# Products in three parts instead of four, earlier loads of x, own tiles ended half a tile earlier, and a separate bank for the gate, in an eight-core hybrid layer (HGRN2, RWKV-7, FFN)

## The chip, the cores and the metric

The kernel runs on the 8 cores of one Trainium2 chip. Cores 0 to 3 are one die, 4 to 7 the other. The metric is the device time of the slowest core, in microseconds (us). A profiled execution gives a trace of one core, here core 6, the slowest; its times count from the first instruction of the span.

Engines: PE is TensorE, DVE VectorE, ACT ScalarE, POOL GpSimd, and SP the engine whose queue issues the DMAs. L12 is line 12 of the kernel.

## The reference

One layer of an encoder over 2048 tokens of width 1024, float32, batch 1.

```
h = rmsnorm(x, norm1_w);  proj = h @ w_in
q, f_logit, i, g = four parts of 512 columns            (HGRN2)
r, k, v (512 each), dw, da (64), dg (128)               (RWKV-7, after token shift and mix)
HGRN2, 4 heads of 128x128:  S_t = diag(f_t) S_{t-1} + (1-f_t) i_t^T ;  o_t = S_t^T q_t
   chunkwise, chunks of 64: scores, decays from a running sum, states
RWKV-7, 8 heads of 64x64:
   w = decay from tanh(dw) @ w2 ;  a = sigmoid(a0 + da @ a2) ;  g = sigmoid(dg) @ g2
   kk = k*k_k / |k*k_k| per head ;  k = k (1 + (a-1) k_a)
   S = S diag(w) - (S kk)(a kk)^T + v k^T ;  y = S r
   y normalised per head, + bonus (r.k.r_k) v, times g
x = x + concat(o_hg, o_rw) @ w_out
x = x + (silu(h2 @ w1) * (h2 @ w3)) @ w2 ;  out = rmsnorm(x)
```

The recurrences run over all tokens in order; everything behind them is computed token by token.

## The kernel before

No core talks to another. Each computes the projections that feed the states (dw and da, k, v, f, i) and both recurrences over all 2048 tokens. Outputs are needed only for its own 256 tokens, which lie last in its order: r, q, g and dg, the products with the state, the output projection and the FFN are done for these alone.

**Blocks, steps, tiles.** `recur()` walks 4 blocks b of 512 tokens, each in 4 units p of 128 channels: 16 project steps s. In each step come the products of one unit's weight tiles k, v, f and i; the first unit of a block has the tile dwda (dw and da together) ahead of them. A tile of weights is 1024x128. `product()` multiplies it with the normalised rows, `three_passes` (L73 to L75) taking high and low parts of both operands: 8 slices of k by 3 passes are 24 matmuls of 128x512. The mixing of the recurrences works on 16 tiles of 128 tokens, two chunks each, and follows LEAD = 6 steps behind: in the loop over n = -6 to 15, project step s = n + 6 and mix tile n are done together, with some parts of tiles n+1 and n+2 (scores, the inversion of the triangular matrices of RWKV-7). Tiles 14 and 15 (FIRST = 14) are the core's own; their mix steps have more slots. Weight tiles of the core's own tokens (dg, r0 to r3, then q and g of 4 units, 13 tiles, 256 or 258 columns) are multiplied in n = 10, 11 and 12. After the recurrences follows `feed()`, from 905 us on.

**Slots.** What sets the order is a written list. A mix step has named slots (`STEADY`, `OPENING`, `HEAD`, `FULL`); a project step has its own (`first`, k0 to k3, v0 to v3, and so on, one for each fourth of a product), and `slots()` spreads the one over the other. Each engine walks all slots with its own `project_slot` and `mix_slot`. PE does the mix slot first and then the project slots that belong to it; ACT, DVE and SP do it the other way round. Every engine works its queue strictly in this order and waits on semaphores for what others make. Names of mix slots: `turn` transposes keys, `sc0` and `sc1` form the scores of two chunks, `y2` to `y32` and `z2` to `z32` the levels of the inversion, `r0`, `u0`, `n0` and `r1`, `u1`, `n1` the two chunks' state work.

**Small products.** In v0 PE multiplies the decay operand (L950, L951), in v2 the one for a (L955, L956), in f0 the sums of squares per head; each stands ahead of its part of the product (L961 ff). L1082 is ACT's exponential and logarithm, L1057 its copies out of PSUM, L63 and L68 the split of an operand in its high and low part, on ACT and DVE. L1417, L1421 to L1423 are DVE's copies that make the operands of the next score and inversion matmuls.

**x.** The next block's x comes in four transfers of two slices each (`X_LOADS`, issued by SP), is squared on ACT (`X_SQUARES`, L1105), added on POOL (`X_ADDS`, L1825) and scaled on DVE (`X_SCALES`); each list gives unit and slot. SP first brings the weight loads up to date (`loads_up_to`, L557, two tiles ahead), then issues stores and x. The mix operands are loaded back from HBM (L626 to L630 for a and for bk_ch), after the stores of the step that made them.

**Own tiles.** `own_begun(w-1)` and `own_ended(w-2)` on ACT and DVE stand at the slot of tile w: they read the PSUM bank of the product, and PE's `bank_free(w - 2)` in `product()` waits for that. Two slots `end0` and `end1` close the list. In n=14 and 15 PE writes the gate product in bank RU, which the state matmuls use too, so r0 of a tile waits until the gated product (`gy`, L1402) of the tile before has read it.

## Time and profile before

| | |
|---|---|
| median of 3 runs | 1140.3 us (1137.99 to 1165.04) |
| profiled execution | 1139.29 us |
| its span (core 6) | 1137.6 us; the 8 cores 1117.0 to 1137.6 |
| PE busy | 1028.3 us, 90% |
| PE weight loads | 821.3 us, 72%, beside the matmuls |
| DVE busy | 761.3 us, 67% |
| ACT busy | 588.4 us, 52% |
| POOL busy | 179.0 us, 16% |
| mean granted clock of TensorE, core 6 | 0.964 |
| HBM | 120.48 MB read, 28.44 MB written, 131 GB/s |

Busy time is the time in which an engine has at least one instruction in work. Ends of matmuls are modelled, and a matmul of the trace lasts longer than the distance to the next one's start, so costs on PE are read from starts. The granted clock is 1.00 at 2.4 GHz and 0.50 at 1.2 GHz. Stages on core 6: preparation to 38 us; block 0 without mixing to 150; blocks 1 to 3 with mixing to 663; step n=9 to 709; the own tiles to 830; the last two mix tiles to 905; then output projection and FFN.

### The profile page before, as it was taken

How to read it: one execution, taken by the hardware profiler on the slowest of the kernel's cores; microseconds unless marked ns; L12 is line 12 of the kernel's file. 1: busy time of each engine (PE TensorE's matmuls, PEld its weight loads, DVE VectorE, ACT ScalarE, POOL GpSimd, SP SyncE). 2: the span in 40 equal slices, each digit the busy share in tenths (PEclk: the TensorE clock that was granted, in tenths of full speed). 3: DMA queues.
4: the chain of work that ended last, by engine and by line, in shares of the span. 5: the costliest groups of instructions: out<-in, count | busy, mean ns of one | idle time of the engine just before them, and what ended most of it. 6: DMA issues, size and time to landing. Idle time of an engine off the chain costs nothing. (4 is left out here: it accounts for less than half of the span.)

```text
span 1137.6 us, 29292 instructions; the slowest of 8 cores (1117.0 to 1137.6 us)
## 1 busy us (share of the span) xinstructions
PE 1028.3 (90%) x12272; PEld 821.3 (72%) x12272; DVE 761.3 (67%) x1185; ACT 588.4 (52%) x1066; POOL 179.0 (16%) x246
## 2 busy tenths in 40 slices
PE   6887969989989999998999997888778998999997
PEld 6665757777766777776677775887777886888885
DVE  5656868779776787887768766674675453454453
ACT  4655656655555665655656655344443344244332
POOL 8423112123011133120202201000011100000000
PEclk9889989999989999999999999998898998999999
DMA  6355445944344545334344444555332296545510
GB/s 149 102 139 148 130 121 140 220 125 129 88 136 109 141 129 158 108 89 134 100 143 121 112 131 136 120 148 136 88 89 76 67 269 220 192 151 212 207 52 37
DMA packets 222322, 150.82 MB, mean 133 GB/s; under 512 B 29040, under 2 KB 212848, under 8 KB 222192
## 3 DMA queue, kind: packets, MB, share of 16 engines
q1 hardware_dynamic: 222192, 148.95, 47.0%
q8 instruction: 98, 1.61, 0.6%
q14 instruction: 32, 0.26, 0.1%
HBM read 120.48 MB, written 28.44 MB: 131 GB/s over the span
## 5 line engine op out<-in xcount | busy, mean ns | idle before, releaser
L73 PE MATMUL r_bank<-rows_hi,r_w_hi 128*128 128x512 f32 (+2 forms) x648 | 274.7, 424 | 19.5 <-ACT rows_hi L63 5.3
L75 PE MATMUL r_bank<-rows_hi,r_w_lo 128*128 128x512 f32 (+2 forms) x648 | 249.6, 385 | 0.0
L74 PE MATMUL r_bank<-rows_lo,r_w_hi 128*128 128x512 f32 (+2 forms) x648 | 249.3, 385 | 0.0
L73 PEld LDWEIGHTS r_bank<-rows_hi,r_w_hi 128*128 128x128 f32 x648 | 127.1, 196 | 53.3 <-issue 20.9
L75 PEld LDWEIGHTS r_bank<-rows_hi,r_w_lo 128*128 128x128 f32 x648 | 127.1, 196 | 24.1
L74 PEld LDWEIGHTS r_bank<-rows_lo,r_w_hi 128*128 128x128 f32 x648 | 127.8, 197 | 21.2 <-issue 4.5
L68 DVE TENSOR_TENSOR r_w_lo<-rows_raw,r_w_hi 128x1024 fp32r<-128x1024 f32 x81 | 105.1, 1297 | 45.8 <-ACT r_w_hi L63 45.6
L1057 ACT ACTIVATE r_ys<-r_bank 128x256 f32<-128x256 f32 x160 | 51.9, 376 | 83.5 <-PE r_bank L698 83.5
L63 ACT ACTIVATE r_w_hi<-rows_raw 128x1024 fp32r<-128x1024 f32 x81 | 85.5, 1056 | 5.7 <-DMA rows_raw<-in_w_in_dram 5.7
L73 PE MATMUL f_bank<-f_up_hi,f_hT_hi 128*128 128x512 f32 x176 | 71.6, 407 | 0.3 <-DVE f_hT_lo L68 0.3
L75 PE MATMUL f_bank<-f_up_hi,f_hT_lo 128*128 128x512 f32 x176 | 69.6, 395 | 0.0
L74 PE MATMUL f_bank<-f_up_lo,f_hT_hi 128*128 128x512 f32 x176 | 69.4, 394 | 0.0
L698 PEld LDWEIGHTS r_bank<-r_ts,r_at 64*64 64x64 f32 x2560 | 46.6, 137 | 28.9 <-issue 20.8
L1057 ACT ACTIVATE r_uv<-r_bank 64x256 f32<-64x256 f32 x128 | 48.4, 378 | 35.6 <-PE r_bank L698 22.9
L1417 DVE COPY_PREDICATED r_ts<-r_lmt,r_bank 128x256 f32<-128x256 int32 x128 | 49.4, 438 | 25.7 <-PE r_bank L698 25.7
L63 ACT ACTIVATE f_mid_hi<-f_bank 128x256 fp32r<-128x256 f32 x22 | 8.3, 384 | 109.5 <-PE f_bank L2129 109.5
L1086 ACT ACTIVATE r_t_e<-r_t_e,prm 128x512 f32<-128x512 f32 x48 | 34.6, 722 | 54.7 <-DVE r_t_e L1482 54.4
L698 PE MATMUL r_bank<-r_ts,r_at 64*64 64x64 f32 x2560 | 57.4, 227 | 5.5 <-DVE r_ts L1423 4.1
L68 DVE TENSOR_TENSOR f_up_lo<-f_up_raw,f_up_hi 128x4096 fp32r<-128x4096 f32 x11 | 48.7, 4426 | 14.9 <-ACT f_up_hi L63 14.9
L68 DVE TENSOR_TENSOR f_mid_lo<-f_bank,f_mid_hi 128x256 fp32r<-128x256 f32 x22 | 9.3, 424 | 67.6 <-ACT f_mid_hi L63 67.6
L1859 POOL COPY r_carry<-r_m_k 128x1 f32<-128x1 f32 x20 | 3.8, 188 | 306.8 <-ACT r_m_k L1092 304.7
L1474 DVE SCALAR_TENSOR_TENSOR r_t_k<-r_bank,prm,r_m_k 128x512 f32<-128x512 f32 x20 | 15.0, 750 | 41.5 <-ACT r_m_k L1092 41.1
(286 smaller groups left out, 2121.4 us busy)
## 6 DMA issues: line engine op xcount, KB each, us to landing
rows_raw<-in_w_in_dram SPq DMA_DIRECT2D x81, 512.0 KB, 4.8
f_up_raw<-in_ffn_w_dram SPq DMA_DIRECT2D x22, 1024.0 KB, 7.5
channels<-in_x_t_dram SPq DMA_DIRECT2D x16, 512.0 KB, 7.8
s_rw<-r_out_bk SPq DMA_DIRECT2D x16, 512.0 KB, 6.1
r_hg_ch<-s_hg SPq DMA_DIRECT2D x16, 512.0 KB, 6.1
rows_raw<-in_ffn_w_dram SPq DMA_DIRECT2D x6, 1024.0 KB, 10.5
f_dn_raw<-in_ffn_w_dram SPq DMA_DIRECT2D x5, 1024.0 KB, 10.4
s_rw<-r_out_v SPq DMA_DIRECT2D x16, 256.0 KB, 4.4
```

Of the source, the lines that this page charges most:

```text
L63: return eng.activation(hi, raw, ACT.Copy)
L68: return eng.tensor_tensor(lo, raw, hi.bitcast(F32), ALU.subtract)
L73: eng.matmul(out, lhs[0], rhs[0], start=first, stop=False)
L74: eng.matmul(out, lhs[0], rhs[1], start=False, stop=False)
L75: return eng.matmul(out, lhs[1], rhs[0], start=False, stop=last)
L698: return pe.matmul(out, lhs, rhs, start=start, stop=stop, skip_group_check=True)
L1057: act.activation(dst, src, ACT.Copy, scale=scale).then_inc(s.sem, s.one(name))
L1086: act.activation(e, e, ACT.Ln, bias=column(prm, COL["one"])).then_inc(s.sem, s.one(ln))
L1417: dve.copy_predicated(ts[n % 2][:, half[g]], block_of_pairs, zbank(l, g)).then_inc(inv_dve(g, l).sem, inv_dve(g, l).one(f"T{l}"))
L1474: dve.scalar_tensor_tensor(out=dst, in0=src, scalar=column(prm, COL["omm"] + c), in1=mm_, op0=ALU.mult, op1=ALU.add).then_inc(s.sem, s.one ...
L1859: pool.tensor_copy(column(carry, c), mm_[:, BLOCK:BLOCK + 1]).then_inc(own.sem, own.one(after))
```

## The change

- A product of k, v, f or i is cut after 3, 6 and 8 slices of k; the fourth part is empty. dwda keeps its four parts, and so does i of the last unit of blocks 0 to 2, whose parts feed the normalisation sums.
- The products of k, v, f and i come first in their slot; the small products of v0, v2 and f0 stand behind the part.
- x is loaded, squared and added in other slots, and the additions are DVE's, no longer POOL's. The split of the next k tile moves to slot n3 in the first step of a block.
- SP issues stores and loads of x ahead of weight loads.
- Each own tile has two slots, its name and its name'; `own_begun(w-1)` stands at the first, `own_ended(w-1)` at the second. n=10 takes the order `HEAD`.
- The gate is written to bank 0. The waits of r0 for `gy` go; the gate waits for it. The negated r of own tiles goes to another buffer (`out["v"]`).
- DVE's wait for the masks comes one step earlier; the closing matmuls without use write bank 1.

```diff
-    X_LOADS = ((0, "f0"), (0, "i2"), (1, "v0"), (1, "i2"))
-    X_SQUARES = ((0, "i2"), (1, "k1"), (1, "i2"), (2, "k3"))
-    X_ADDS = ((), (1, "v1"), (2, "k1"), (2, "v1"))
+    X_LOADS = ((0, "v0"), (0, "f1"), (0, "i2"), (1, "k2"))
+    X_SQUARES = ((0, "i3"), (1, "k3"), (1, "f3"), (2, "k3"))
+    X_ADDS = ((), (1, "v2"), (2, "k2"), (2, "v2"))
     own_names = [(kind + str(p)).replace("dg0", "dg") for _, kind, p, _ in tiles[W0:]]
-    own_names += ["end0", "end1"]
-    OWN_CUT = (0, 5, 10, 15)
+    own_names += ["end0"]
+    own_ends = [name + "'" for name in own_names]
+    OWN_CUT = (0, 5, 10, 14)
...
-        own = own_names[OWN_CUT[s - STEPS]:OWN_CUT[s - STEPS + 1]]
-        return ["first", "store"] + own if s == STEPS else own
+        own = [q for name in own_names[OWN_CUT[s - STEPS]:OWN_CUT[s - STEPS + 1]] for q in (name, name + "'")]
+        return ["first", own[0], "store"] + own[1:] if s == STEPS else own
...
-        if name == "first" and s > 0:
+        if name == ("n3" if p == 0 else "first") and s > 0:
...
-        if n == -2:
+        if n in (-2, FIRST - 4):
             return HEAD
...  (SP)
-                loads_up_to(due[0])
-                if split_at(s, name) >= 0:
-                    due[0] = split_at(s, name) + SLOTS
-                if s >= STEPS and name in own_names and own_names.index(name) >= 2:
-                    own_store(W0 + own_names.index(name) - 2)
+                if name in own_ends[1:]:
+                    own_store(W0 + own_ends.index(name) - 1)
...  (the x load and the stores, unchanged, stand here)
+                loads_up_to(due[0])
+                if split_at(s, name) >= 0:
+                    due[0] = split_at(s, name) + SLOTS
...  (PE, product)
-                for k in range(KT * part // parts, KT * (part + 1) // parts):
+                thirds = parts == 4 and kind in "kvfi" and not (kind == "i" and u == UNITS - 1 and b < LAST)
+                cut = (0, 3, 6, KT, KT) if thirds else [KT * i // parts for i in range(parts + 1)]
+                if cut[part] == KT:
+                    return
+                for k in range(cut[part], cut[part + 1]):
...  (PE, project_slot: this now stands ahead of the small products)
+                if name[0] in "kvfi" and name != "first":
+                    product(b, name[0], p, int(name[1]), 4)
...  (PE, the gate, in the slot g0)
                     pe.wait_ge(loaded_o, 48)
-                    pe.wait_ge(BDVE.sem, BDVE.at(n, "a1"))
-                    mm(bank[RU][:, :], sdg, g2[:, :]).then_inc(OBPE.sem, OBPE.one("gate"))
+                    for g in range(2):
+                        pe.wait_ge(GDVE[g].sem, GDVE[g].at(NT - 1, "T8"))
+                    pe.wait_ge(OBDVE.sem, OBDVE.at(o(n) - 1, "gy"))
+                    mm(bank[0][:, :], sdg, g2[:, :]).then_inc(OBPE.sem, OBPE.one("gate"))
...  (ACT and DVE, own tiles)
-                    if name in own_names:
-                        w = W0 + own_names.index(name)
-                        if w - 2 >= W0:
-                            own_ended(w - 2)
-                        if W0 <= w - 1 < NW:
-                            own_begun(w - 1)
+                    if name in own_names[1:]:
+                        own_begun(W0 + own_names.index(name) - 1)
+                    elif name in own_ends[1:]:
+                        own_ended(W0 + own_ends.index(name) - 1)
...  (ACT, r0; PE's wait in the state product of chunk 0 goes likewise)
-                    if is_own(n - 1):
-                        act.wait_ge(OBDVE.sem, OBDVE.at(o(n - 1), "gy"))
-                    copy(rneg[:, half[0]], b8[RU][:, 0:U], BACT, "R0", -1.0)
+                    copy(minus_r(n)[:, half[0]], b8[RU][:, 0:U], BACT, "R0", -1.0)
...  (DVE; the same function goes from POOL)
+            def add_squares(b, j):
+                dve.wait_ge(NSQ.sem, NSQ.at(b, f"s{j}"))
+                tt(sums[:, :, :], sums[:, :, :], squares[:, :, :], ALU.add, NADD, f"a{j}")
+                if j == PAIRS - 1:
+                    dve.wait_ge(NADD.sem, NADD.at(b, f"a{j}"))
+                    tt(sums[:, 0], sums[:, 0], sums[:, 1], ALU.add, NADD, "a")
```

## Rows read from the trace of the kernel before

**Rows 1.** The cores, with span and mean granted clock

```profile
core 6: 1137.6 us, clock 0.964
```

**Rows 2.** Busy us by stretch: stretch, length, PE, PEld, DVE, ACT, POOL, clock, DMA

```profile
38.00:150.00 112.00, 97.47 (x382) 76.40 (x383) 76.69 (x89) 67.30 (x107) 30.59 (x36) 0.92 0.51 131
...
473.00:663.00 190.00, 182.45 (x2687) 138.72 (x2686) 144.24 (x258) 115.00 (x237) 28.99 (x41) 1.00 0.42 117
...
709.00:830.00 121.00, 100.75 (x2107) 93.33 (x2111) 76.14 (x164) 49.88 (x117) 5.11 (x7) 0.91 0.50 127
```

**Rows 3.** The same view of two short stretches around waits

```profile
39.00:45.83 6.83, 6.17 (x15) 4.85 (x16) 5.11 (x7) 4.01 (x6) 0.72 (x2) 0.50 0.40 130
429.50:436.00 6.50, 4.92 (x83) 4.39 (x84) 4.81 (x10) 5.20 (x13) 0.00 (x0) 1.00 0.36 86
```

**Rows 4.** What PE waited for: total us, times, longest

```profile
PE r_bank L698 <- DMA r_bk_ch<-s_rw: 10.5, 2, 5.9
PE r_bank L955 <- ACT r_t_e L1082: 9.2, 2, 5.0
PE r_bank L950 <- issue: 8.2, 3, 2.8
PE r_bank L698 <- DVE r_ts L1417: 6.7, 6, 2.4
...
PE r_bank L950 <- DVE r_hst L1453: 2.7, 2, 1.4
```

**Rows 5.** Timeline of ACT, block 0: start, us, engine, line, operation [idle before, releaser]

```profile
71.39 1.06 ACT L1105 ACTIVATE r_squares<-channels 128x1024 f32<-128x1024 f32 x1 [6.54 <-DMA channels<-in_x_t_dram]
...
103.47 1.06 ACT L1105 ACTIVATE r_squares<-channels 128x1024 f32<-128x1024 f32 x1 [5.28 <-DMA channels<-in_x_t_dram]
```

**Rows 6.** Timeline of the DMA queue (SPq) there

```profile
61.74 0.71 SPq L555 DMA_DIRECT2D channels<-in_x_t_dram  x1
```

**Rows 7.** Timeline of all engines, step n=7

```profile
601.89 0.66 ACT L1057 ACTIVATE r_ys<-r_bank 128x256 f32<-128x256 f32 x2 [1.12 <-PE r_bank L698]
...
603.85 0.75 DVE L1638 SCALAR_TENSOR_TENSOR r_t_kk<-r_t_k,prm,r_t_ln 128x512 f32<-128x512 f32 x1 [1.68 <-ACT r_t_ln L1082]
...
616.64 0.69 PE L698 MATMUL r_bank<-r_al,r_bk_ch 64*64 64x64 f32 x32
```

**Rows 8.** Timeline of DVE and POOL around an addition

```profile
445.10 3.24 POOL L1825 TENSOR_TENSOR r_sums<-r_sums,r_squares 128x1024 f32<-128x1024 f32 x1
...
446.02 0.41 DVE L1402 TENSOR_TENSOR r_nst<-r_nst,r_bank 128x256 f32<-128x256 f32 x1
...
446.47 2.16 DVE L1402 TENSOR_TENSOR r_nst<-r_nst,r_keep_L 128x256 f32<-128x256 f32 x1
```

**Rows 9.** Timeline of PE at three groups of small matmuls

```profile
313.42 0.40 PE L75 MATMUL r_bank<-rows_hi,r_w_lo 128*128 128x512 f32 x1
...
315.17 0.39 PE L74 MATMUL r_bank<-rows_lo,r_w_hi 128*128 128x512 f32 x1
...
370.15 0.40 PE L75 MATMUL r_bank<-rows_hi,r_w_lo 128*128 128x512 f32 x1
...
371.42 0.39 PE L74 MATMUL r_bank<-rows_lo,r_w_hi 128*128 128x512 f32 x1
...
598.61 0.40 PE L75 MATMUL r_bank<-rows_hi,r_w_lo 128*128 128x512 f32 x1
...
599.89 0.39 PE L74 MATMUL r_bank<-rows_lo,r_w_hi 128*128 128x512 f32 x1
```

**Rows 10.** Timeline in the own tiles, DMA queue and PE

```profile
726.97 0.65 SPq L564 DMA_DIRECT2D rows_raw<-in_w_in_dram  x1
...
737.31 0.36 PE L73 MATMUL r_bank<-rows_hi,r_w_hi 128*128 128x258 f32 x1 [2.45 <-DVE r_w_lo L68]
...
775.20 0.35 PE L73 MATMUL r_bank<-rows_hi,r_w_hi 128*128 128x256 f32 x1 [1.77 <-ACT r_w_hi L63]
```

**Rows 11.** Timeline of PE, r0 of the last tile

```profile
878.20 1.12 PE L698 MATMUL r_bank<-r_uv,r_sc 64*64 64x64 f32 x16 [4.06 <-DVE channels L1402]
```

More of the change, by code:

```diff
@@ L386, in recur @@
         ry = sb("ry", [P, U, 2, 64])
-        rneg = ry[:, :, :, :].rearrange("p a b c -> p (a b) c")
+        rneg = [ry[:, :, :, :].rearrange("p a b c -> p (a b) c"), out["v"][:, :].rearrange("p (a c) -> p a c", c=64)]
         bon = sb("bon", [P, H])
@@ L819, in B_u @@
                     for q in range(2):
-                        last = mm(b8[RU][ROWS[q ^ c], U + u], pb[n % 3][ROWS[q], c * U + u], rneg[ROWS[q], c * U + u])
+                        last = mm(b8[RU][ROWS[q ^ c], U + u], pb[n % 3][ROWS[q], c * U + u], minus_r(n)[ROWS[q], c * U + u])
                 last.then_inc(BPE.sem, BPE.one(f"u{c}"))
@@ L912, in product @@
                     bank_free(w - 2)
-                for k in range(KT * part // parts, KT * (part + 1) // parts):
+                thirds = parts == 4 and kind in "kvfi" and not (kind == "i" and u == UNITS - 1 and b < LAST)
[3 more added lines that the diff above has]
+                for k in range(cut[part], cut[part + 1]):
                     last = three_passes(pe, prod(w)[:, first:BLOCK], (wt[w % SLOTS][0][:, k], wt[w % SLOTS][1][:, k]),
                                         (hT[0][:, k, first:BLOCK], hT[1][:, k, first:BLOCK]), k == 0, k == KT - 1)
-                if part == parts - 1:
+                if cut[part + 1] == KT:
                     last.then_inc(PROD.sem, PROD.one("w"))
@@ L963, in project_slot @@
                     pe.matmul(SMALL[:, :], headsum[:, :], t["kk"][:, :], start=True, stop=True).then_inc(RPE.sem, RPE.one("ss"))
-                if name[0] in "kvfi" and name != "first":
-                    product(b, name[0], p, int(name[1]), 4)
             def mix_slot(n, name):
@@ L1047, in _ @@
             for _ in range(34):
-                mm(bank[0][:, 0:P], ones[:, :], ident[:, :])
+                mm(bank[1][:, 0:P], ones[:, :], ident[:, :])
         @block.scalar
@@ L1345, in mix_slot @@
                     act.wait_ge(BPE.sem, BPE.at(n, "r1"))
-                    copy(rneg[:, half[1]], b8[RU][:, 0:U], BACT, "R1", -1.0)
+                    copy(minus_r(n)[:, half[1]], b8[RU][:, 0:U], BACT, "R1", -1.0)
                     if full:
@@ L1397, in _ @@
         def _(dve):
-            begin(dve, [rows.LO, NSC, NLO, LDVE, RDVE, HDVE, XDVE, YDVE, TDVE, ADVE, *GDVE, *CDVE, BDVE, HDVES, OBDVE])
+            begin(dve, [rows.LO, NADD, NSC, NLO, LDVE, RDVE, HDVE, XDVE, YDVE, TDVE, ADVE, *GDVE, *CDVE, BDVE, HDVES, OBDVE])
             ahead = [0]
@@ L1560, in project_slot @@
                 if s >= STEPS:
[L1561 to L1566 removed]
+                    if name in own_names[1:]:
+                        own_begun(W0 + own_names.index(name) - 1)
+                    elif name in own_ends[1:]:
+                        own_ended(W0 + own_ends.index(name) - 1)
                     weights_up_to(split_at(s, name))
                     return
+                if (p, name) in X_ADDS and b < LAST:
+                    add_squares(b + 1, X_ADDS.index((p, name)))
                 if (p, name) in X_SCALES and b < LAST:
@@ L1859, in back @@
                 pool.tensor_copy(column(carry, c), mm_[:, BLOCK:BLOCK + 1]).then_inc(own.sem, own.one(after))
-            def add_squares(b, j):
-                pool.wait_ge(NSQ.sem, NSQ.at(b, f"s{j}"))
-                tt(sums[:, :, :], sums[:, :, :], squares[:, :, :], ALU.add, NADD, f"a{j}")
-                pool.wait_ge(NADD.sem, NADD.at(b, f"a{j}"))
-                if j == PAIRS - 1:
-                    tt(sums[:, 0], sums[:, 0], sums[:, 1], ALU.add, NADD, "a")
             def project_slot(s, name):
@@ L1872, in project_slot @@
                 own = b == LAST
-                if (p, name) in X_ADDS and b < LAST:
-                    add_squares(b + 1, X_ADDS.index((p, name)))
                 if name == "first" and p == 0:
```

20 lines of the change are left out of this document (9 added, 11 removed).

## The prediction

> **What bounds the kernel now.** I began with the core list, since the time is that of the slowest core: core 6 spans 1137.6 us of an execution that took 1139.3, so 1.7 us lie around the span, and the median of the runs shown (1140.3) is 1.0 above this execution [rows 1]. The stretches come next. In the middle of the kernel TensorE (PE) has hardly a hole (182.5 of 190 us, clock 1.00), but in the first block it idles 14.5 of 112 us at a mean granted clock of 0.92, and in the own tiles 20 of 121 at 0.91 [rows 2]. A clock of 0.92 over 112 us means 18 us at the lower level, 1.2 GHz, and 0.91 over 121 means 22 us. The third view is such stretches alone: 39.00 to 45.83 had the clock at 0.50 with PE busy 6.2 us right behind a wait of 2.8, while 1.6 us without work in 429.5 to 436 left it at 1.00 [rows 3, 4]. So waits are paid twice here when they are long and once when they are short.
>
> The table of PE's waits says which to look at [rows 4]: the two of L955 (9.2 us), the three of L950 (8.2), the two for the transfer of bk_ch (10.5), and a dozen short ones of L698 for the recurrence's DVE work.
>
> **The change part by part.**
>
> *x sooner, block 0.* The squares (L1105) keep ScalarE (ACT) idle 6.54 and 5.28 us for a transfer of x [rows 5]; ACT's next work is the exponential that L955 needs, so PE waits 5.0 and 4.1 us [rows 4]. The transfer is issued by SP at 61.74 and lands 9.6 us later [rows 5, 6]. The change issues it two to four slots of the loop sooner and squares it one to three slots later; a slot holds six matmuls, 1.4 us at the full clock and 2.6 at half, so four to six slots cover 6.5 us. Both waits go: −9.2. SP's order changes too: two stores and the x issue, at 0.4 to 0.7 us each, now stand ahead of a weight load. That load runs two tiles ahead, so I count 0, and up to +1 if that lead is lost once.
>
> *Small products behind a part.* In block 0 the wait of L950 (2.81 us at 39.66) falls behind nine matmuls of 0.43 us each at the low clock, 3.8 us: −2.8. The shorter waits of this stretch are what is left of its idle time: 14.5, and 1.2 of the L950 wait that lies before 38 us, less the 12.0 named: 3.7, of which I take 3.0. Waits together −15.0, of 15.7.
>
> *Block 0's clock.* The low stretches hold PE work of about 15 us, which costs half of it, 7.5. Without their waits I take back 6.5. Against both stands the cadence of VectorE (DVE), busy 76.7 of 112 us already [rows 2]: it has a 94 us stretch to do this in and gets the additions below. I keep back 3.5. **Block 0: −15.0 −6.5 +3.5 = −18.**
>
> *Additions from POOL to DVE.* Three adds of 128x1024 and one of 128x512 per block, three times. A 128x256 add takes 0.41 on DVE, so a 128x1024 one at most 1.64 and the four together 5.7 us a block, spread over three slots [rows 8]. What goes: beside the POOL add at 445.10 (3.24 us) the same operation at 446.47 took 2.16 [rows 8], 1.75 too long. Bounds: a gain of 1.75 for each of three adds to a loss of 5.7 a block where DVE is on the path, and nothing where it isn't. I take 0, because gain and price of one add are then alike (1.75 and 1.64). The row shows a DVE operation held for most of a POOL add. The Trainium skill, "SBUF — State Buffer", section "SBUF: two separate sides", states it harder: DVE and GpSimd share one port pair as an exclusive lock and the loser fully blocks. By that rule, as an estimate, the move pays 1.75 us at up to nine places, 15 us at most, and the time would be near the first rival's below.
>
> *Three parts, not four.* Each tile's 24 matmuls stay. What changes is how often PE turns between the products and the small tiled matmuls. Row by row: between 598.61 and 599.89 lies one group of small matmuls, which costs 1.28 less two product intervals of 0.233 = 0.81; another alone 371.42 − 370.15 less the same = 0.80; the two side by side 315.17 − 313.42 less the same = 1.28 [rows 9]. So a turn that is saved is worth 0.33. The empty fourth part joins two pairs in each step: −0.68, over 12 steps −8.2. The other two waits of L950 (8.2 less 2.8) and the two of hst (2.7) fall behind a longer part: −6.9 of 8.1, since three slices (9 × 0.233 = 2.1 us) cover 2.1 of each L950 wait and both of hst. Mixing would win 15.1.
>
> But the chain takes it back. In step n=7 the y4 matmuls release ACT's copies at 601.89, behind which ACT makes the root that L1638 needs, on DVE at 603.85, which waited 1.68 for ACT; from there DVE's queue runs on to the transpose that sc0 of the next step needs, and PE starts that sc0 at 616.64, just in time: the row shows no idle ahead of it [rows 7]. That chain has no slack today. y4 now comes two slices of k later (6 × 0.233 = 1.40) less one saved turn: +1.06. So a step that this chain binds grows by 1.06 where it would have shrunk by 0.68, and gives back 1.74. Going through the steps, two (n=7, 8) are wholly bound and the others together worth five more (the waits of L698 for r_ts L1417 are there already in six places [rows 4]); 7.2 × 1.74 = 12.5. **Mixing: −15.1 +12.5 = −2.6.** To this I add 1.9: in one place (near 520 us) several short waits stand close together, and one stretch of half clock more, with some 4 of 6.8 us worked as in the row at 39.00 or fewer, costs about that [rows 3].
>
> *Own tiles.* The first wait is the transfer of bk_ch, 5.9 us of PE [rows 4]. The stores that feed it go ahead of the weight load in SP's queue, and this step's new order puts u0, y16 and a product of 24 narrow matmuls (0.12 us each [rows 10]: 2.9 us) ahead of sc0: −5.7, 0.2 stays. The third weight tile waited 2.45 us: its load went out at 726.97 only, behind four loads of the next tile's operands [rows 10], which wait for work of the recurrence; with a tile's slot split in two it should go ahead of them. Five waits like the one at 775.20 (1.77) add up to 6.4; they are for a PSUM bank that ACT and DVE still read, and the ends now come half a tile sooner [rows 10]. Together −8.8. Clock: the 22 us at the low level cost up to half of themselves, 10.4; with its waits gone I take back 4.5. Chain +1.1. That is −17.9, from which I hold back 30% of the 13.3 of the last two terms, because DVE (76.1 of 121) and the r_ts waits are there to be met next. **Own: −14.**
>
> *Gate in a bank of its own.* r0 of the last tile stands 4.06 us for the gated product of the tile before [rows 11]. Now it needs only its own scores; but ACT, which copies its result, is busy with the splits of rows to just that point, so I let 3.1 of the 4.06 go. The gate waits for gy itself, with slots to spare. **Tail: −3.1**; ends −4.1 and 0. The mask wait of DVE a step earlier meets masks long made; copying to another buffer and warming another bank change no instruction: 0.
>
> Sum: −18 −2.6 +1.9 −14 −3.1 = −35.8, on 1139.3: **1104 us**. Within 2% means 1117.5 to 1163, about what a measurement of this kernel can tell from no change.
>
> **Rivals.**
>
> *PE alone decides* (0.12). The chain has slack in other steps than 7 and 8 and the own tiles flow: −18 −15.1 −17.9 −3.1 = −54, **1085**. For it: PE is busy 96% of mixing [rows 2]. Against: the chain without slack [rows 7]. Beside it, the Trainium skill, "TensorEngine Tiling (Array Packing)", section "Key Properties": a change of tiling mode drains TensorE. By that rule alone mixing ends 8.2 sooner and the chain nowhere counts; the trace agrees with 0.33 us for one saved turn.
>
> *Gains go into the next waits* (0.24). Block 0 falls to DVE's and ACT's cadence (−10), each own tile to the recurrence (−7), mixing +3, tail −1.5: −15.5, **1124**.
>
> *x comes no sooner* (0.09), so that this part of the change doesn't do what it says. If SP reaches the load late because it stands at a store or a buffer ahead of it, L955 keeps waiting: −9.2 and most of the clock are not won, some 12: **1116**.
>
> *The joined waits pull the clock down: slower* (0.06). Each of 12 steps gets a wait of 1.74 at sc0. If each starts a 6.8 us stretch at 1.2 GHz, with some 6 us of work in it [rows 3], a step pays 1.74 + 3.0: 12 of them +57, less the 6.9 of L950 and hst: +50; with −35.1 of the other stages +15, **1154**. It decides (the sum passes zero) once 9 of the 12 steps do so. Against it: the 1.6 idle us of 429.5 to 436 left the clock at 1.00.
>
> The forecast has 0.49. Range: from the PE-bound case (1085, and 1083 with its bounds) to the hidden-gain case (1124, and 1126 with its own). **Faster** by over 2%: 0.49 × 0.95 + 0.12 + 0.24 × 0.25 + 0.09 × 0.5 = 0.69; **slower** by over 2%, the upper part of the last rival: 0.04; between: 0.27.
>
> **What would show it.** Block 0 (38 to the first mixing) 18 us shorter, no L955 wait over 1 us, clock above 0.97. In n=7 and 8 a wait of 1.5 to 2 us ahead of the bk_ch matmuls, and those steps 1 us longer. In the own tiles no bk_ch wait over 1 us, no bank wait, clock about 0.95. Only short waits at r0 of the last tile. I am wrong if L955 still waits for squares, if mixing shrinks by 10 (then the chain had slack), or if the clock falls in steps that hold 1.00 now.

## The result, and the profile after

The changed kernel takes 1105.95 us (median of 4 runs, 1104.67 to 1115.16), against 1140.34 for the kernel before beside it; the ratio is 0.972, with a 95% interval from 0.966 to 0.979. It is faster by 2.8%. The profiled execution took 1104.67 us, its slowest core spans 1103.0. I had forecast 1104. The number came out; several of its terms did not, and they happened to cancel. The rest of this document is about those.

The core list first (core, span, granted clock). Before, core 6 stood apart at 1137.6 with a clock of 0.964 [rows 1]; now it is among the fastest and core 5 is last:

```profile
core 5: 1103.0 us, clock 0.973
core 6: 1090.8 us, clock 0.980
```

Busy times by stretch of core 5 come next (stretch, length, then busy us of PE, PE's weight loads, DVE, ACT, POOL, then granted clock, DMA share, GB/s). They answer to [rows 2]:

```profile
38.00:135.00 97.00, 93.38 (x395) 73.00 (x393) 78.15 (x100) 70.91 (x113) 25.27 (x37) 1.00 0.56 158
135.00:147.00 12.00, 8.58 (x54) 6.22 (x55) 9.25 (x10) 6.16 (x9) 0.00 (x0) 0.72 0.71 163
...
448.00:633.00 185.00, 175.16 (x2596) 135.22 (x2594) 142.53 (x254) 110.67 (x227) 28.93 (x41) 0.99 0.43 119
...
679.00:790.00 111.00, 94.43 (x2028) 87.49 (x2026) 75.23 (x159) 50.64 (x119) 3.84 (x6) 0.94 0.55 142
```

In block 0 PE now idles 3.6 of 97 us at full clock, where it idled 14.5 of 112 at 0.92; the second line holds the wait that ends the block, 3.81 us. In mixing it idles more than before: 9.8 of 185 us, where it was 7.6 of 190. The table of PE's waits says for what (line, releaser, total us, times, longest):

```profile
PE r_bank L703 <- DVE r_ts L1426: 17.1, 18, 2.6
PE r_bank L703 <- ACT r_ys L1066: 7.4, 13, 1.4
PE r_bank L703 <- DVE r_ts L1432: 6.6, 4, 3.6
...
PE r_bank L703 <- DMA r_bk_ch<-s_rw: 2.7, 1, 2.7
...
PE r_bank L959 <- issue: 2.0, 3, 0.7
```

L703 is the small tiled matmul (L698 before), L1426 DVE's masked copy (L1417 before), L959 the decay product (L950 before). What [rows 4] had at the top is gone: L950 (8.2 us) is 2.0, L955 (9.2) is absent, bk_ch (10.5) is 2.7. The waits for the masked copy rose from 6.7 us in 6 places to 17.1 in 18.

To compare more kernels than one, I read the same moments from the trace of every core and take the median of the eight. "Block 0" runs from the first matmul of its first k product to the first of block 1's dwda product; the next stretches end with the y4 matmuls of steps n=-2, 2, 6 and 9; then r0 of n=10, n1 of n=12, n1 of n=13, n1 of n=15, the end. All in us:

| stretch | before, median | before, core 6 | after, median | after, core 5 | change of medians |
|---|---|---|---|---|---|
| start | 32.5 | 31.2 | 32.6 | 34.3 | +0.1 |
| block 0 | 117.3 | 121.7 | 102.8 | 102.9 | -14.5 |
| to y4 of n=-2 | 31.9 | 32.9 | 27.2 | 26.6 | -4.7 |
| to y4 of n=2 | 182.0 | 182.3 | 177.8 | 179.1 | -4.2 |
| to y4 of n=6 | 187.8 | 187.4 | 183.6 | 184.2 | -4.2 |
| to y4 of n=9 | 131.1 | 131.1 | 135.1 | 135.2 | +4.0 |
| to r0 of n=10 | 16.0 | 16.0 | 14.6 | 14.6 | -1.4 |
| own tiles, to n1 of n=12 | 112.0 | 118.6 | 105.8 | 105.4 | -6.2 |
| n=13 | 26.9 | 24.9 | 28.7 | 31.3 | +1.8 |
| n=14 and 15 | 47.4 | 47.2 | 46.0 | 46.4 | -1.4 |
| rest | 238.5 | 244.4 | 242.0 | 243.0 | +3.5 |

One of these marks moves with the change. In n=9 y4 stands behind four slices of its f product before and behind six after, 1.4 us of PE work. So the rows "to y4 of n=9" and "to r0 of n=10" have to be read together: +2.6, and -5.8 for mixing as a whole, from y4 of n=-2 to r0 of n=10 (516.9 and 511.1, the medians added up). In n=-2, 2 and 6 no slice of f stands ahead of y4 in either kernel.

### The profile page after: what moved, and what is told of

Same layout as the page of the kernel before. It is cut to its first block and busy times, and to the rows that moved or that the text cites. A ratio compares the mean times of both kernels' runs of the same rounds, so it can differ in the third digit from the quotient of the medians.

```text
span 1103.0 us, 29290 instructions; the slowest of 8 cores (1087.5 to 1103.0 us)
## 1 busy us (share of the span) xinstructions
PE 1015.1 (92%) x12272; PEld 819.3 (74%) x12272; DVE 755.6 (69%) x1197; ACT 590.7 (54%) x1066; POOL 147.6 (13%) x234
## 3 DMA queue, kind: packets, MB, share of 16 engines
q8 instruction: 98, 1.61, 0.6%
## 5 line engine op out<-in xcount | busy, mean ns | idle before, releaser
L73 PE MATMUL r_bank<-rows_hi,r_w_hi 128*128 128x512 f32 (+2 forms) x648 | 267.3, 412 | 13.1 <-DVE rows_lo L68 6.3
L74 PE MATMUL r_bank<-rows_lo,r_w_hi 128*128 128x512 f32 (+2 forms) x648 | 246.4, 380 | 0.0
L75 PE MATMUL r_bank<-rows_hi,r_w_lo 128*128 128x512 f32 (+2 forms) x648 | 246.3, 380 | 0.0
L75 PEld LDWEIGHTS r_bank<-rows_hi,r_w_lo 128*128 128x128 f32 x648 | 124.8, 193 | 23.7
L74 PEld LDWEIGHTS r_bank<-rows_lo,r_w_hi 128*128 128x128 f32 x648 | 125.5, 194 | 18.0 <-issue 1.4
L68 DVE TENSOR_TENSOR r_w_lo<-rows_raw,r_w_hi 128x1024 fp32r<-128x1024 f32 x81 | 100.2, 1237 | 34.0 <-ACT r_w_hi L63 33.6
L703 PEld LDWEIGHTS r_bank<-r_ts,r_at 64*64 64x64 f32 x2560 | 45.8, 135 | 36.5 <-issue 19.8
L703 PE MATMUL r_bank<-r_ts,r_at 64*64 64x64 f32 x2560 | 56.1, 225 | 13.0 <-DVE r_ts L1432 6.6
L1426 DVE COPY_PREDICATED r_ts<-r_lmt,r_bank 128x256 f32<-128x256 int32 x128 | 49.4, 439 | 22.2 <-PE r_bank L703 22.1
L1095 ACT ACTIVATE r_t_e<-r_t_e,prm 128x512 f32<-128x512 f32 x48 | 34.9, 727 | 51.1 <-DVE r_t_e L1491 50.9
L1066 ACT ACTIVATE r_uv<-r_bank 64x256 f32<-64x256 f32 x128 | 48.4, 378 | 25.5 <-PE r_bank L703 17.1
L703 PEld LDWEIGHTS r_bank<-r_ys,r_pb 64*64 64x64 f32 x1536 | 27.8, 136 | 22.4 <-issue 13.1
## 6 DMA issues: line engine op xcount, KB each, us to landing
f_dn_raw<-in_ffn_w_dram SPq DMA_DIRECT2D x5, 1024.0 KB, 10.2
```

Of the source, the lines that this page charges most:

```text
L68: return eng.tensor_tensor(lo, raw, hi.bitcast(F32), ALU.subtract)
L73: eng.matmul(out, lhs[0], rhs[0], start=first, stop=False)
L74: eng.matmul(out, lhs[0], rhs[1], start=False, stop=False)
L75: return eng.matmul(out, lhs[1], rhs[0], start=False, stop=last)
L703: return pe.matmul(out, lhs, rhs, start=start, stop=stop, skip_group_check=True)
L1066: act.activation(dst, src, ACT.Copy, scale=scale).then_inc(s.sem, s.one(name))
```

## The experiments

All but one are edits of the changed kernel, whose median is 1106. The kernel before took 1136 to 1137 on the chips that ran them, 3 us less than beside the result, so where a few us matter I go by the stretches. Where a core's own tiles are the same code (experiments 1 to 3, 5, 7, 11 and 12), own tiles and n=13 together took 133.0 to 136.4 us, so differences under some 2 us there tell nothing. None leaves out work of the computation.

### 1. Four parts again

```diff
-                thirds = parts == 4 and kind in "kvfi" and not (kind == "i" and u == UNITS - 1 and b < LAST)
+                thirds = False
```

> The changed kernel with its products cut in four parts again; small products stay behind a part, everything else stays. Theory (a chain from y4 through ACT's copies, L1280, L1654 and DVE's queue to sc0 binds the steps): y4 comes 1.06 us sooner, so steps n=7 and 8 shrink from 43.2 to 42.35 us and the waits of 1.46 us ahead of sc0 there go; the joins it loses cost 0.68 a step elsewhere. The total comes out within 4 us of the changed kernel (1102 to 1110). Rival (PE alone decides): each of 12 steps grows by 0.68, total +8 us (1114), no step shrinks.

It took 1097.35 us, 8.6 less than the changed kernel (5.5 if the 3 us between the chips are taken off). Timeline of PE, the sc0 matmuls of two steps in a row, first the changed kernel:

```profile
590.50 0.69 PE L703 MATMUL r_bank<-r_al,r_bk_ch 64*64 64x64 f32 x32 [1.47 <-DVE r_ts L1426]
...
633.73 0.69 PE L703 MATMUL r_bank<-r_al,r_bk_ch 64*64 64x64 f32 x32 [1.46 <-DVE r_ts L1426]
```

Then with four parts:

```profile
582.43 0.69 PE L703 MATMUL r_bank<-r_al,r_bk_ch 64*64 64x64 f32 x32
...
624.77 0.69 PE L703 MATMUL r_bank<-r_al,r_bk_ch 64*64 64x64 f32 x32
```

A step is 43.23 us and 42.34: 0.89 less with four parts, and the wait of 1.47 is gone. That is the length it had before, and 0.17 from the 1.06 I had worked out. From y4 of n=-2 to r0 of n=10 the medians add up to 511.1 us with three parts and 501.8 with four. The cut in three, which gives the change its name, costs 9.2 us there; it gives back 1.9 us in n=-2. Four parts also cover less of the decay product's wait (1.31 us instead of 0.65 in n=2), so the chain by itself costs somewhat more than that. The sign of the theory is right, its size is not: I expected the totals within 4 us of each other. The rival, by which PE alone decides, is out: it wanted a slower kernel.

### 2. The f product cut after 2, 4 and 8

```diff
-                cut = (0, 3, 6, KT, KT) if thirds else [KT * i // parts for i in range(parts + 1)]
+                cut = ((0, 2, 4, KT, KT) if kind == "f" else (0, 3, 6, KT, KT)) if thirds else [...]
```

> The changed kernel with the f product alone cut after 2, 4 and 8 slices of k instead of 3, 6 and 8: as many turns of PE as before, y4 two slices (1.4 us) sooner. Theory (chain): L1280 then no longer stands behind the copies of y4 but behind DVE's L1651, 1.15 us sooner; the waits ahead of sc0 (1.77, 0.67, 1.32, 0.68, 1.47, 1.46 us on the profiled core) shrink by up to 1.15 each, steps n=7 and 8 take 42.1 us instead of 43.2, total about -6 us (1100). Rival (the order of PE's work decides, or DVE's queue behind L1654 is held by something else): no change, 1106.

1086.09 us, 20 less than the changed kernel (17 if the 3 us between the chips are taken off), where I had expected 6. Timeline of ACT and DVE in n=7, first the changed kernel, then this one:

```profile
574.49 0.68 DVE L1651 TENSOR_SCALAR r_t_ln<-r_bank 128x512 f32<-128x512 f32 x1
...
576.34 0.64 ACT L1280 ACTIVATE r_t_ln<-r_t_ln 128x512 f32<-128x512 f32 x1
...
577.76 0.75 DVE L1654 SCALAR_TENSOR_TENSOR r_t_kk<-r_t_k,prm,r_t_ln 128x512 f32<-128x512 f32 x1 [2.60 <-ACT r_t_ln L1091]
```

```profile
557.96 0.68 DVE L1651 TENSOR_SCALAR r_t_ln<-r_bank 128x512 f32<-128x512 f32 x1
...
558.67 0.63 ACT L1280 ACTIVATE r_t_ln<-r_t_ln 128x512 f32<-128x512 f32 x1
...
560.10 0.75 DVE L1654 SCALAR_TENSOR_TENSOR r_t_kk<-r_t_k,prm,r_t_ln 128x512 f32<-128x512 f32 x1 [1.46 <-ACT r_t_ln L1091]
```

DVE waits 1.46 us for the root instead of 2.60. L1280 now starts 0.03 us after L1651 ends, so the copies of y4 no longer hold it up; L1651 does. The sc0 matmuls follow:

```profile
572.81 0.69 PE L703 MATMUL r_bank<-r_al,r_bk_ch 64*64 64x64 f32 x32 [0.54 <-DVE r_ts L1426]
...
614.87 0.69 PE L703 MATMUL r_bank<-r_al,r_bk_ch 64*64 64x64 f32 x32 [0.54 <-DVE r_ts L1426]
```

42.06 us a step, against the 42.1 expected. PE turns as often, and DVE's wait fell by what the theory said. In a step like n=7 the edit moves y4 and u1 forward by two slices, and y32 and the product for the sums of squares, which L1651 reads, by one. The last of these could be a rival, but L1651 starts without a wait in both kernels, behind DVE's own queue, so it was not late for that product. What held L1280 in the changed kernel was y4's copies, and the chain is shown.

What I had wrong is how much it costs. From y4 of n=-2 to r0 of n=10 the medians add up to 496.5 us instead of 511.1, 14.6 less. PE's waits for L1426 tell most of it: 17.1 us in the changed kernel, and now

```profile
PE r_bank L703 <- DVE r_ts L1426: 6.2, 9, 1.8
```

I had counted six waits ahead of sc0; there are nine, and the three that I left out are among the longest (2.56, 1.61 and 1.75 us). The longest, in n=-1, has the clock at 0.50 behind it for 3.4 us on seven of the eight cores of the changed kernel, and on none with four parts or with this cut:

```profile
181.75 0.77 PE L703 MATMUL r_bank<-r_al,r_bk_ch 64*64 64x64 f32 x32 [2.56 <-DVE r_ts L1426]
```

Core 0, the one without it, takes 176.2 us to y4 of n=2, where the median takes 177.8. The waits for y and z levels in n=1 and n=5 were no part of my sum either: 0.83 us for L1426, which goes, and 1.10 for ACT's copies, of which 0.85 stays. By step, r0 to r0, the medians are (us):

| step | three parts | four parts | f after 2, 4, 8 | three less four |
|---|---|---|---|---|
| y4 of n=-2 to r0 of n=0 | 59.3 | 54.9 | 55.7 | +4.3 |
| n=0 and n=4, each | 43.1 | 43.2 | 42.3 | -0.1 |
| n=1 and n=5, each | 44.5 | 43.6 | 43.3 | +0.9 |
| n=2 | 52.2 | 52.0 | 51.1 | +0.2 |
| n=3 | 43.1 | 42.4 | 41.9 | +0.7 |
| n=6 | 53.1 | 52.1 | 51.0 | +1.0 |
| n=7 and n=8, each | 43.2 | 42.3 | 42.1 | +0.9 |
| n=9 | 41.5 | 41.8 | 40.9 | -0.4 |

### 3. x in its old slots

```diff
-    X_LOADS = ((0, "v0"), (0, "f1"), (0, "i2"), (1, "k2"))
+    X_LOADS = ((0, "f0"), (0, "i2"), (1, "v0"), (1, "i2"))
...  (squares and additions likewise)
```

> The changed kernel with loads, squares and additions of x in their old slots (additions stay on DVE, SP's order stays new). Theory: in block 0 ACT waits 5 to 6 us at two squares again and PE 4 to 5 us at the a product (L964), and the clock falls behind each: block 0 grows from 102.8 us by 9 to 14 us, the kernel to 1115 to 1120. Rival (SP's new order or the cover of the small products made the gain): block 0 grows by under 3 us.

Block 0 takes 109.8 us, 7.0 more where 9 to 14 were expected; the kernel 1107.64. Neither theory holds as written. The squares wait for x again, 3.55 and 4.47 us on ACT, but PE's wait at the a product does not return: that product now stands behind three slices, and what waits is the one for the sums of squares (L972) after it, 1.5 and 2.5 us.

### 4. The new slots of x alone, in the kernel before

```diff
-    X_LOADS = ((0, "f0"), (0, "i2"), (1, "v0"), (1, "i2"))
+    X_LOADS = ((0, "v0"), (0, "f1"), (0, "i2"), (1, "k2"))
...  (squares and additions likewise, additions on POOL)
```

> The kernel before with the new slots of x alone (loads, squares, additions; additions stay on POOL, products in four parts, small ones ahead of them). Undoing these slots in the changed kernel cost block 0 7.0 us of the 14.5 gained. Theory (the parts overlap: small products behind a part hide some of ACT's lateness, so either one alone does most): block 0 shrinks from 117.3 us by 9 to 12, the two waits at L955 fall under 1 us each, mixing stays. Rival (the parts add up): it shrinks by 7.

1122.25 us, block 0 108.7, so 8.6 less than before. That is between theory and rival (9 to 12, or 7), 0.4 short of the one and 1.6 above the other: the parts overlap, but by 1.6 us only (8.6 alone, 7.0 when undone). The two waits at L955 (9.2 us) are gone, ACT's squares at 64.99 and 91.72 wait for nothing, and PE waits 1.06 and 2.14 us at the next small product, L963, as in experiment 3.

### 5. The small products ahead of their part

```diff
-                if name[0] in "kvfi" and name != "first":
-                    product(b, name[0], p, int(name[1]), 4)
                 if name == "v0":
...  (the small products of v0, v2, f0)
+                if name[0] in "kvfi" and name != "first":
+                    product(b, name[0], p, int(name[1]), 4)
```

> The changed kernel with the small products of v0, v2 and f0 ahead of their part again (three parts, x early, all else as changed). Theory (the cover by three slices is the part of block 0's gain that the slots of x did not make, 7.5 of 14.5 us): block 0 grows from 102.8 to 108 to 111 us, with waits of 1 to 4 us at L959, L964 and L972, and in mixing w waits of 1 to 3 us come back once or twice a block, +6. Total +10 to +14. Rival (SP's order or the additions made it): block 0 under 104.

1116.33 us. Block 0 takes 105.2, only 2.4 more, so the expected size (5 to 8) is missed there. In mixing it costs more than expected: 0.9, 4.5 and 3.9 us in the stretches to y4 of n=-2, 2 and 6. The wait is in the profile (L957 is the decay product here):

```profile
PE r_bank L957 <- issue: 9.7, 4, 2.9
```

The [rows 4] wait of 8.2 us is back, and with it 11.7 us of the kernel.

### 6. Weight loads first in SP's queue

```diff
+                loads_up_to(due[0])
+                if split_at(s, name) >= 0:
+                    due[0] = split_at(s, name) + SLOTS
                 if name in own_ends[1:]:
...  (stores and loads of x)
-                loads_up_to(due[0])
...
```

> The changed kernel with SP's weight loads ahead of the stores and the loads of x again, as before the change. Theory: the first mix step read its bk_ch late (a wait of 4.62 us at 164.5 before) because the stores of step s=3 stood behind a weight load that waited for a split; so with the old order a wait of 3 to 5 us returns ahead of sc0 in n=-2 and the stretch from the first product of block 1 to y4 of n=-2 grows from 27.2 us to 30 to 32; block 0 (102.8 us) changes by under 1 and n=10 gets a bk_ch wait of 1 to 3 us. Total +4 to +8. Rival (the new order of slots and three parts removed that wait, not the queue): the stretch stays at 27, total unchanged.

1112.81 us over only 2 runs (1105.27 and 1120.36), so the total says little. The stretch to y4 of n=-2 takes 29.6 us instead of 27.2 (30 to 32 expected), and the profiled core has the wait again, in a smaller form:

```profile
147.62 0.84 PE L703 MATMUL r_bank<-r_al,r_bk_ch 64*64 64x64 f32 x32 [2.69 <-DMA r_bk_ch<-s_rw]
```

Block 0 stays at 102.8. Half of the gain of 4.7 us in this stretch is the queue's order. The wait at n=10 came as well, although a product stands ahead of sc0 there: on three of the eight cores, with 0.9 to 3.0 us, where no core of the changed kernel has one over 0.6.

```profile
690.90 1.13 PE L703 MATMUL r_bank<-r_al,r_bk_ch 64*64 64x64 f32 x32 [2.99 <-DMA r_bk_ch<-s_rw]
```

Before the change all eight had 4.6 to 7.9 us there, so the new order of slots covers most of it and SP's order the rest. Own tiles and n=13 were no longer for it (132.6 us).

### 7. The additions on POOL again

```diff
-            def add_squares(b, j):
-                dve.wait_ge(NSQ.sem, NSQ.at(b, f"s{j}"))
...
+            def add_squares(b, j):
+                pool.wait_ge(NSQ.sem, NSQ.at(b, f"s{j}"))
...  (the same two additions, called from POOL's project_slot)
```

> The changed kernel with the additions of squares on POOL again, in their new slots. Theory: DVE's operations beside a POOL add are held (0.41 becomes 2.16 in the kernel before), and in mixing DVE is on the chain that ends a step; the two blocks with mixing and additions each grow by 1 to 3 us (y4 of n=-2 to y4 of n=2: 177.8 us now; of n=2 to n=6: 183.6), total +2 to +6. Rival (an add costs DVE its own 1.3 us, as much as the hold): within 1 us.

1105.2 us in 2 runs; the total does not tell. The stretches do: block 0 takes 106.5, 3.7 more, and mixing 1.4 and 0.6 more. Timeline of DVE and POOL:

```profile
237.09 3.25 POOL L1832 TENSOR_TENSOR r_sums<-r_sums,r_squares 128x1024 f32<-128x1024 f32 x1
```

```profile
238.02 0.41 DVE L1411 TENSOR_TENSOR r_nst<-r_nst,r_bank 128x256 f32<-128x256 f32 x1
238.46 2.17 DVE L1411 TENSOR_TENSOR r_nst<-r_nst,r_keep_L 128x256 f32<-128x256 f32 x1
240.55 1.50 DVE L1491 TENSOR_SCALAR r_t_e<-r_t_e 128x512 f32<-128x512 f32 x1
```

The hold of [rows 8] returns to the hundredth (2.17, there 2.16). In the changed kernel the same operation at 237.14 takes 0.42, and the addition itself 1.22 on DVE. The held operation ends at 240.63, 0.29 us behind the end of the POOL add. The first operation, at 238.02, reads one operand from PSUM and is not held (0.41). In block 0 the hold is longer: a product of 128x512 at 78.32 takes 2.89 us instead of 0.68, and PE waits 2.01 us for the split behind it. By the Trainium skill, "SBUF — State Buffer", section "SBUF: two separate sides", DVE and GpSimd share a port pair as an exclusive lock, which a DVE operation with two SBUF inputs needs against a GpSimd one that reads SBUF; the trace agrees for these operations. The estimate by this rule allowed 15 us; 5.7 came.

### 8. The own tiles in single slots

```diff
-                    if name in own_names[1:]:
-                        own_begun(W0 + own_names.index(name) - 1)
-                    elif name in own_ends[1:]:
-                        own_ended(W0 + own_ends.index(name) - 1)
+                    if name in own_names:
+                        w = W0 + own_names.index(name)
+                        if w - 2 >= W0:
+                            own_ended(w - 2)
+                        if W0 <= w - 1 < NW:
+                            own_begun(w - 1)
```

> The changed kernel with the own tiles in single slots again (two ends at the close, an end read two tiles later), n=10 in its new order. Theory: the bank waits come back, five of 1.1 to 1.8 us, and part of the low clock; the own tiles (from r0 of n=10 to n1 of n=12) grow from 105.8 us by 4 to 8. Rival (the recurrence's DVE and ACT chain sets these steps, the bank waits only stand where another wait would): under 2 us.

1104.38 us, no slower than the changed kernel. The bank waits are back (PE's waits, line and releaser as above; L1495 and L1571 are DVE's ends of own tiles):

```profile
PE r_bank L73 <- DVE r_out_own_rh L1495: 2.4, 2, 1.2
...
PE r_bank L73 <- DVE r_out_own_rk L1571: 2.0, 2, 1.1
PE r_bank L73 <- ACT r_w_hi L63: 2.0, 2, 1.6
```

That is 6.4 us, the size that I had read before the change (the last row is for a split of weights, the others are for the bank). Yet the own tiles take 107.1 instead of 105.8 and n=13 27.5 instead of 28.7: together 134.6 and 134.5, where the theory wanted 4 to 8 more. The rival holds: these waits stood where the core would have waited anyway, to within the scatter of 2 us.

### 9. sc1 ahead of n0 in n=10

```diff
-    HEAD: turn r0 turn1 u0 y16 sc0 n0 sc1 z16 y2 ...
+    n=10: turn r0 turn1 u0 y16 sc0 sc1 n0 z16 y2 ...
```

> The changed kernel with sc1 ahead of n0 in the first step of the own tiles (n=10). Theory: the wait of 3.56 us at 693.6 is for DVE, whose queue holds the work of the dg tile (686.4 to 690.5) ahead of the operands that sc1 makes; with sc1 first it goes, and with it the low clock behind it: -3.5 and up to -1.7 more, 1101 to 1102.5. Rival (the transposes for the next inversion come as late anyway, or the dg tile's work then holds up something else): within 1 us of the changed kernel.

In the changed kernel the order of n=10 puts the dg tile's work on DVE ahead of the operands of y2, which DVE makes from sc0 and sc1. Timeline of DVE in the changed kernel, then of PE:

```profile
687.72 1.75 DVE L1541 RECIPROCAL r_own_s<-r_own_e 128x256 f32<-128x256 f32 x1
689.39 1.16 DVE L68 TENSOR_TENSOR r_w_lo<-rows_raw,r_w_hi 128x1024 fp32r<-128x1024 f32 x1
690.47 0.41 DVE L1411 TENSOR_TENSOR r_sc<-r_bank,mk 128x256 f32<-128x256 f32 x1
...
693.09 0.44 DVE L1432 STREAM_TRANSPOSE r_ts<-r_unit 64x256 f32<-64x256 f32 x1
```

```profile
693.58 0.69 PE L703 MATMUL r_bank<-r_ts,r_at 64*64 64x64 f32 x32 [3.56 <-DVE r_ts L1432]
```

With sc1 sooner, that wait goes and another comes, at r0's weight tile, whose split now stands behind the same work:

```profile
691.36 0.55 PE L73 MATMUL r_bank<-rows_hi,r_w_hi 128*128 128x258 f32 x1 [2.83 <-issue]
```

The own tiles take 105.0 instead of 105.8 and the kernel 1103.08, which is not told apart from 1106. The wait moved.

### 10. Splits first in n=10, and a product ahead of sc0 in n=12

```diff
+        if n in (-2, FIRST - 2):
+            return HEAD
...  (n=10 as in 9, f cut as in 2; ACT and DVE, project_slot)
+                    if s == STEPS:
+                        weights_up_to(split_at(s, name))
                     if name in own_names[1:]:
```

> Three edits on the changed kernel: the f product cut after 2, 4 and 8; in n=10 sc1 ahead of n0 and, in that project step, the split of the next weight tile ahead of the own tile's work on ACT and DVE; n=12 in the order of n=-2, so that a product stands ahead of sc0. Theory: the first gave 1086; with the split first the wait of 2.83 us at r0, which took the place of the 3.56 us one, goes (-3), and the bk_ch wait of 2.7 to 3.1 us in n=12 is covered (-3); 1080. Rival (the own steps are bound by DVE's sum of work, waits only move): 1085 to 1087.

1089.29 us, against 1086.09 for the cut of f alone on another chip. Own tiles and n=13 take 106.7 and 30.9, where the cut of f alone has 105.9 and 29.5. Again the rival, and a little worse than it: on the profiled core the wait of 3.56 us in n=10 has become several of 0.2 to 1.7, together no less; the wait for bk_ch in n=12 shrank from 3.1 to 1.9, and the next one there, for DVE's L1432, grew from 1.55 to 3.95.

### 11. The gate in the bank of the state matmuls

```diff
-                    mm(bank[0][:, :], sdg, g2[:, :]).then_inc(OBPE.sem, OBPE.one("gate"))
+                    mm(bank[RU][:, :], sdg, g2[:, :]).then_inc(OBPE.sem, OBPE.one("gate"))
...  (PE and ACT, r0)
+                    if is_own(n - 1):
+                        act.wait_ge(OBDVE.sem, OBDVE.at(o(n - 1), "gy"))
```

> The changed kernel with the gate in bank RU again and r0 of the last tile waiting for gy. Theory: the wait of 4 us ahead of r0 of n=15 comes back and the stretch from n1 of n=14 to n1 of n=15 grows from 22.9 us to 24.5 (its length before), +1.6. Rival (my prediction's size): +3.1.

1106.11 us. n1 of n=14 to n1 of n=15 takes 24.8 us instead of 22.9: 1.9 us, near the theory's 1.6. The wait is the one of [rows 11], to the hundredth:

```profile
847.21 1.08 PE L703 MATMUL r_bank<-r_uv,r_sc 64*64 64x64 f32 x15 [4.06 <-DVE channels L1413]
```

In the changed kernel PE waits 2.62 us at the next transposes instead, for ACT's r_ktok, which stands behind a split of 1.90 us (rows_hi, 128x2048):

```profile
844.86 1.90 ACT L63 ACTIVATE rows_hi<-rows_raw 128x2048 fp32r<-128x2048 f32 x1
...
846.66 0.58 ACT L1066 ACTIVATE r_ktok<-r_bank 128x512 f32<-128x512 f32 x1
...
847.30 0.66 PE L850 MATMUL r_bank<-ident,r_hg_ch 128*128 128x128 f32 x4 [2.62 <-ACT r_ktok L1066]
```

### 12. The f cut, and DVE's last product behind the operands of sc0

```diff
                 for name, ps in slots(n):
                     for q in ps:
-                        project_slot(n + LEAD, q)
+                        if q != "i3" or n < -2:
+                            project_slot(n + LEAD, q)
                     if n >= -2:
                         mix_slot(n, name)
+                        if "i3" in ps:
+                            project_slot(n + LEAD, "i3")
```

> The changed kernel with the f product cut after 2, 4 and 8 (1086 us) and, on DVE, the last product of a step (L1494, r_out_kt) behind the operands of the next sc0 instead of ahead of them. Theory: sc0 still waits 1.57, 1.77, 0.24, 0.39, 0.38, 0.54 and 0.54 us for L1426, ahead of which DVE spends 0.69 us on r_out_kt and in some steps waits 0.70 more for its factor; those waits shrink by up to 1.4 each, 4 to 5 us together, total 1082. Rival (PE or the y and z levels bind by now): within 1 us of 1086.

1081.06 us, ratio to the kernel before 0.950 (0.947 to 0.953): 5% faster than it, and 25 us less than the change (22 with the 3 us between the chips taken off). The steps:

```profile
569.68 0.69 PE L703 MATMUL r_bank<-r_al,r_bk_ch 64*64 64x64 f32 x32
...
611.18 0.69 PE L703 MATMUL r_bank<-r_al,r_bk_ch 64*64 64x64 f32 x32
```

41.50 us and no wait: in this step PE alone is left. (In n=1 and 2 PE still waits 0.85, 1.31 and 0.66 us.) That is 0.84 below the step with four parts, which had no wait either. Two saved turns are 0.66 of it, so here the joins pay; where the other 0.18 is from stays open.

## Why the prediction was right, and where it was not

**Block 0 (-18).** On core 6, from which it was worked out, it measured -18.8 (121.7 to 102.9); on the median core -14.5. All eight cores now take 102.7 to 102.9, while they spread from 112.4 to 121.7 before. That spread goes with the low clock: in this block it was at 0.50 for 6.8 us on the two shortest cores (112.4 and 115.1), 10.2 on the next (116.0), 13.6 on four (117.0 to 119.9) and 17.0 on core 6. Now no core has it there ahead of the wait that ends the block. Undoing parts one at a time costs 7.0 (slots of x), 3.7 (additions) and 2.4 (small products), 13.1 in sum. The 3.5 that I held back for DVE's cadence were not needed in full. One wait that I had not priced stands at the first product of block 1, 3.81 us for the split of x, where it was 1.77: part of what block 0 gained went into it. The clock is at 0.50 right behind it, as the first of these two stretches of core 5 shows (the view of [rows 3]); the second holds a wait of 1.75 us ahead of sc0, and its clock is 1.00:

```profile
137.87:144.70 6.83, 5.54 (x14) 3.86 (x13) 6.50 (x7) 4.06 (x6) 0.00 (x0) 0.50 0.79 166
545.00:552.00 7.00, 5.25 (x87) 4.54 (x86) 4.27 (x10) 5.72 (x15) 0.00 (x0) 1.00 0.22 66
```

**The first mix step (nothing).** [rows 4] had two waits for bk_ch, 10.5 us; I priced the 5.9 of n=10 and forgot the other 4.6, in n=-2. So that term was put at nothing without a reason. The stretch lost 4.7 us, 2.4 of them by SP's order. The wait is gone on core 5 and two others; five cores still have one of 0.9 to 2.5 us, where all eight had 1.8 to 4.6.

**Additions (0).** A gain of 3.7 in block 0 (part of its -14.5) and 2.0 in mixing. The bounds were stated; the value between them was taken by setting the addition's own time against the hold, but the hold had two victims (2.17 and 1.50) and the addition costs 1.22, not 1.64.

**Mixing (-2.6, with +1.9 for one low stretch).** Measured from y4 of n=-2 to r0 of n=10: -5.8. Its terms miss by more than their sum. The small products: -6.9 predicted, -8.4 to the two y4 marks and -9.3 with n=-2. Joins and chain together: +4.3 predicted, +9.2 measured. The joins' 8.2 has to be given back first, so the chain took 17.4, where the prediction had "7.2 × 1.74", 12.5. Against four parts (the table of experiment 2) that count was good from n=0 on: the ten steps grew by 5.0 us, which with their joins (6.8 us) is 11.8, or 6.8 × 1.74. In n=7 and 8 the place of the new wait (1.47 and 1.46 us for 1.5 to 2 forecast) and the growth (0.89 for 1.06) were nearly as written. The step that failed is that the first two, n=-2 and -1, got no bill of their own: they grew by 4.3. PE's waits there are 3.1 us longer than with four parts (5.3 and 2.1 on the profiled cores), and the wait of 2.56 brought the low clock, some 1.6 us, on seven of eight cores. So the low stretch that I had put at +1.9 did come, but there and not near 520 us; near 500 two of the eight cores have one.

**Own tiles (-14).** -4.4 on the median core up to n1 of n=13, and -9.3 on core 6. The wait for bk_ch in n=10 went as said, but in n=12 all eight cores now have one, of 0.9 to 3.7 us, where three waited at that place before; the forecast was none over 1. The term of -8.8 for bank and weights failed: undoing the half slots changes nothing (134.6 and 134.5). It had been read off PE's waits without asking what PE would wait for next; that was the r_ts row of L1432, then bk_ch in n=12 (2.7 us on core 5). Two of its five waits, the one at 775.20 among them, the profile puts down to a split of weights and not to the bank [rows 10]. The new order of n=10 also had a price that I did not name, 3.56 us behind the work of the dg tile on DVE.

**Tail (-3.1).** -1.6, and +1.9 when undone. ACT's queue, which I had named as the next bound, is it: 2.6 of the 4.06 us came back as the wait for r_ktok. Behind it, output projection and FFN took 3.5 us more on the median core though nothing in them changed. Five of the eight cores now have a wait of 2.3 to 5.2 us there with a stretch at 0.50 behind it, near 915 us; before, two had one (4.6 and 5.1). The others wait 0.8 to 1.1 us and take 238.0 to 238.7 us in both kernels. On core 5 the wait begins with a weight of the FFN, for which ACT stands 3.02 us. In experiments 1, 3, 6 and 8, whose code is the same there, the median is 238.4 to 238.8. So the 3.5 us belong to this execution and not to the change; why the weight is late on some cores stays open.

**The sum.** Predicted -35.8 on core 6's execution, measured -34.6. By stage, on the median core: block 0 -14.5 for -18, first mix step -4.7 for 0, mixing -5.8 for -0.7, own tiles -4.4 for -14, tail -1.4 for -3.1, and +3.5 behind it for 0. Against gains forecast too large (15 us in block 0, own tiles and tail together) stand gains that were not forecast (10 in the first mix step and in mixing), and that they cancel for the most part is luck. The rest of the agreement is the choice of core: core 6 stood 11 us above the median core before (1137.6 and 1126.3), while core 5 stands 6 above it now (1103.0 and 1096.6), so the median core gained 29.7 us, 5 less than the slowest one. A sum worked out on the slowest core takes its bad luck with the clock for a part of what can be won.

**The rivals.** "PE alone decides" is false for this kernel; in experiment 12 it is true of the step n=7. There a saved turn pays (41.50 us a step), while behind DVE's chain it does not (43.23). By the Trainium skill, "TensorEngine Tiling (Array Packing)", section "Key Properties", a change of tiling mode drains TensorE; the rows' 0.33 us for a saved turn agree, but that every saved turn shortens the kernel does not follow from it. "Gains go into the next waits" holds for the own tiles and the tail. The slower case came in small part: the waits ahead of sc0 are there, but core 5 has three low stretches of 3.4 us in mixing (at 182, 312 and 496 us), not one a step. The sign that I had named for being wrong, a low clock in steps that held 1.00, is there at 182 us on seven of the eight cores.

## What to carry to other kernels

When an edit makes each packet of the busiest engine larger, look at what the other engines get last before the packet: here three slices instead of two moved one small group by 1.4 us, and a chain over ACT and DVE made most steps longer, by up to 1.0 us, while the engine was still 95% busy. The place where the late group stands can be changed alone (f cut after 2, 4, 8), and that turned a loss of 9.2 us against four parts into a gain of 5.3. A mark for measuring a stretch has to stand behind the same work in both kernels: y4 of n=9 did not, and moved 1.4 us from one row to the next. A wait in PE's table is worth its length only if the engine it waits for has room behind it. Undoing one part and reading stretches, not totals, tells which.

## What the runs showed of the hardware that I had not expected

The same PE work at the same clock repeats to 0.1 us: block 0 takes 102.7 to 102.9 us on all eight cores once its only long wait is the one that ends it, whereas it spread over 9 us before. DVE's RECIPROCAL of 128x256 took 1.75 us where its other operations of that shape took 0.3 to 0.5, and this one instruction is half of the wait of 3.56 us in the first own tile. A DVE operation with one operand in PSUM ran beside a POOL add at its usual 0.41 us, while the next, with both in SBUF (2.17 for 0.43), and a one-input one behind it (1.50 for 0.42) were held.
